# Layer 0's output, up and down GEMMs and layer 1's input GEMM in one program, near and context tokens in turn

### What does this kernel compute?

```python
xl = xl + m_l[2] * rmsnorm(yl @ w_out[i], g_mix_post[i])
hl = modulate(rmsnorm(xl, g_ffn_pre[i]), m_l[3], m_l[4])
xl = xl + m_l[5] * rmsnorm(conv_ffn(hl, w_up[i], conv_w[i], conv_b[i], w_down[i]), g_ffn_post[i])
...  # the same for xc, yc with the context modulation m_c; then, in layer 1:
hl = modulate(rmsnorm(xl, g_mix_pre[i]), m_l[0], m_l[1])
q, k, v = jnp.split(h @ w_in, [cut_q, cut_k], axis=-1)
```

### Which lines change?

`layer0_stage` takes the place of the four calls of `gemm_stage`. Near (g = 0) and context (g = 1) become separate jobs of TensorE, in the order: out near (8 blocks), out context (8), up near (44), down near (8), up context (44), down context (8), in1's key and value blocks near (4), query blocks (8), key and value blocks context (4). w_o0's split parts are kept for both groups, in the space of the hidden tiles; w_up0, w_dn0 and the key and value blocks of w_c are loaded and split once for each group. w_dn0 comes in pieces of 8, 8 and 6 k-tiles. Split weights have three slots in place of two, PSUM six one-bank slots.

x, y and the hidden tiles stay in SBUF; only x2's 130 columns and proj1 are stored. The norm and residual of one group are written into the program orders of the engines between the blocks of the other group: near's between the blocks of out context and of up context, context's between those of up near and of in1. Normalise and scale become one instruction, and the low part of h is computed from the shift (`normalise`, `modulate`, `low_part`). GpSimd masks the ends of h, subtracts the hidden tiles' low parts, and adds three of eight residual tiles.

```diff
+def layer0_stage(nc, net, name="l0"):
+    SIZE, COL0 = (NEAR, CTXN), (0, NEAR)
+    KC = 8
+    D_RUNS = [(a, min(a + KC, FT)) for a in range(0, FT, KC)]
+    RAW, RING, BANKS = 3, 3, 6
+    U_AT = {0: 0, 1: NU + DS * KD}
+    D_AT = {0: NU, 1: 2 * NU + DS * KD}
+    I_AT = {0: 2 * (NU + DS * KD), 1: 2 * (NU + DS * KD) + KVB}
+    POOL_ADDS = (1, 4, 6)
...
+            @block.sync
+                load_weights(0)
+                for k in range(KD):
+                    sp.dma_start(y[0][:, k, :], net.y0_d[k * P:(k + 1) * P, WIN_OFF:WIN_OFF + NEAR]).then_inc(y_in[k], 16)
+                    if 1 <= k < RAW:
+                        load_weights(k)
+                sp.dma_start(y[1][:], net.y0_d.rearrange("(k p) t -> p k t", p=P)[:, :, WIN:QTOK]).then_inc(y_in[KD], 16)
+                for g in range(2):
+                    rows = net.x_near.rearrange("(k p) t -> p k t", p=P)[:, :, COL0[g]:COL0[g] + SIZE[g]]
+                    sp.dma_start(xt[g][:], rows).then_inc(x_in[g], 16)
+                for n in range(RAW, LOADS):
+                    raw_free(sp, n - RAW)
+                    load_weights(n)
...
+            @block.scalar
+                def modulate(g, ci, d):
+                    shift = mod_of(g, ci, d)[1]
+                    act.wait_ge(tn_s[g], KD * ci + d + 1)
+                    act.activation(h_hi[g][:, d, :], two[g][d % 2][:], ACT.Identity, bias=shift).then_inc(hi_s[g], 1)
+                    if ci and not g:
+                        act.activation(query[:, d, :], two[0][d % 2][:, EDGE_AT:EDGE_AT + EDGED], ACT.Identity, bias=shift).then_inc(kept[0], 1)
...
+                def up(g, squares, modulations):
+                    for b in range(NU):
+                        convolve(g, b)
+                        ring_split(U_AT[g] + b + RING)
+                        if b >= 2 and b % 2 == 0:
+                            hid_high(g, b // 2 - 1)
+                        for d in squares(b):
+                            square(1 - g, g, d)
+                        for d in modulations(b):
+                            modulate(1 - g, g, d)
+                    hid_high(g, FT - 1)
...
+                up(0, one_at(4), one_at(17))
+                down(0)
+                up(1, one_at(4), one_at(17))
+                down(1)
...
+            @block.vector
+                def normalise(g, ci, d):
...
+                    dve.scalar_tensor_tensor(two[g][d % 2][:], xt[g][:, d, :], mod_of(g, ci, d)[0], ps_root[g], ALU.mult, ALU.mult).then_inc(tn_s[g], 1)
...
+                for b in range(KD):
+                    if b == 5:
+                        mean_squares(0, 1)
+                    if b == KD - 1:
+                        normals_of_near(0, KD // 2)
+                    add_y(1, 0, b)
+                    for d in {1: (0, 1, 2), 2: (3, 4, 5, 6, 7)}.get(b, ()):
+                        residual(0, 0, d)
+                    for d in {2: (0, 1, 2), 3: (3, 4, 5), 4: (6, 7)}.get(b, ()):
+                        add_x(0, 0, d)
+                    if 4 <= b < 4 + RING:
+                        ring_split(b - 4)
+                normals_of_near(KD // 2, KD)
+
+                def up(g, post, residuals, squares, pre, normals):
+                    for b in range(NU):
+                        taps(g, b)
+                        ring_split(U_AT[g] + b + RING)
+                        if b == post:
+                            mean_squares(1 - g, 2 * g)
+                        for d in residuals(b):
+                            residual(1 - g, g, d)
+                        for d in squares(b):
+                            add_x(1 - g, g, d)
+                        if b == pre:
+                            mean_squares(1 - g, 2 * g + 1)
+                        for d in normals(b):
+                            normalise(1 - g, g, d)
+                        for d in normals(b - 1):
+                            low_part(1 - g, g, d)
...
+                up(0, 1, one_at(3), one_at(5), 14, one_at(17))
+                down(0)
+                up(1, 1, one_at(3), one_at(5), 14, one_at(17))
+                down(1)
...
+            @block.tensor
...
+                for b in range(KD):
+                    out_job(1, b)
+                    if b == 0:
+                        means(0, 0)
+                    if b == 1:
+                        roots(0, 0)
+                    if b == 5:
+                        means(0, 1)
+                    if b == 6:
+                        roots(0, 1)
...
+                up(0, (1, 3, 13, 15))
+                for b in range(KD):
+                    down_job(0, b)
+                up(1, (1, 3, 13, 15))
+                for b in range(KD):
+                    down_job(1, b)
+                for b in range(KVB):
+                    split_job(J_I[0] + b, 0, b, I_AT[0] + b, lambda k: (lo_s[0], KD + k + 1))
+                    if b == 0:
+                        means(1, 2)
+                    if b == 1:
+                        roots(1, 2)
+                    if b == KVB - 1:
+                        means(1, 3)
+                for b in range(QB):
+                    query_job(b)
+                    if b == 1:
+                        roots(1, 3)
+                for b in range(KVB):
+                    split_job(J_I[1] + b, 1, b, I_AT[1] + b, lambda k: (lo_s[1], KD + k + 1))
...
-            gemm_stage(nc, net, "out0", S_NEAR, net.w_o0, ring=ring, started=False, after=(net.w_up0, KD), load=lambda k: [(to, rows(net.y0_d, k)[:, src]) for to, src in near],
-                       close=(0, 0, lambda d: rows(net.x_near, d), net.x1_d, True))
-            gemm_stage(nc, net, "up0", S_NEAR, net.w_up0, ring=ring, after=(net.w_dn0, FT // 2), norm=(0, 1, near_ends, False), ffn=(0, net.hid0_d))
...
+        layer0_stage(nc, net)
```

More of the change, by code:

```diff
@@ L115, in __init__ @@
             ins[n] for n in ("w_o0", "w_up0", "w_dn0", "w_o1", "w_up1", "w_dn1"))
-        self.projn_d, self.proja_d, self.y0_d, self.x1_d, self.hid0_d = (scratch[n] for n in ("projn", "proja", "y0", "x1", "hid0"))
+        self.projn_d, self.proja_d, self.y0_d = (scratch[n] for n in ("projn", "proja", "y0"))
         self.x2_d, self.proj1_d, self.y1_d, self.x3_d, self.hid1_d = (scratch[n] for n in ("x2", "proj1", "y1", "x3", "hid1"))
@@ L1942 @@
 QUERY_BLOCKS = (NAW + KW + VW) // P
-SCRATCH = {"projn": (2 * NAW, TOK), "proja": (ROWS_A, TOK), "y0": (D, QTOK), "x1": (D, T0), "hid0": (DFF, T0), "x2": (D, T0),
+SCRATCH = {"projn": (2 * NAW, TOK), "proja": (ROWS_A, TOK), "y0": (D, QTOK), "x2": (D, EDGED),
            "proj1": (IN_C, T0), "y1": (D, EDGED), "x3": (D, EDGED), "hid1": (DFF, OWN)}
@@ L1965, in trunk @@
         net.x_stored, net.x_stores = ctx.enter_context(nc.semaphore("x_stored")), 0
+        net.x2_out = ctx.enter_context(nc.semaphore("x2_out"))
         net.stored, net.stores = [ctx.enter_context(nc.semaphore(f"stored{r}")) for r in range(4)], [0] * 4
@@ L2004, in trunk @@
             gemm_stage(nc, net, "out1", S_EDGED, net.w_o1, **own, load=net.y1_d, after=(net.w_up1, KD),
-                       close=(1, 0, lambda d: rows(net.x2_d, d)[:, EDGE_AT:EDGE_AT + EDGED], net.x3_d, True))
+                       close=(1, 0, lambda d: rows(net.x2_d, d), net.x3_d, True))
             gemm_stage(nc, net, "up1", S_EDGED, net.w_up1, **own, norm=(1, 1, edged_ends, False), ffn=(1, net.hid1_d), after=(net.w_dn1, FT // 2))
```

408 lines of the change are left out of this document (added).

### What did one profiled run look like?

One profiled execution on the slowest core, in us unless ns is written; L12 is line 12 of the kernel. 1 busy time (PEld: TensorE's weight loads), 2 busy tenths in 40 slices (PEclk: granted clock), 3 DMA queues, 4 the chain that ended last, 5 costly groups with the idle time before them and its releaser, 6 DMA issues. The chain is left out here.

```text
span 1780.0 us, 24516 instructions; the slowest of 8 cores (1750.9 to 1780.0 us)
## 1 busy us (share of the span) xinstructions
PE 1435.0 (81%) x9972; PEld 1287.0 (72%) x9972; DVE 761.3 (43%) x1452; ACT 529.4 (30%) x941; POOL 239.3 (13%) x233
## 2 busy tenths in 40 slices
PE   3699679994798973875839999998799939576978
PEld 2388679883566632665839999998699938466978
DVE  4632462114354537673284544554512162462431
ACT  2330222102333426323233333332521131343310
POOL 0301130001122002221040000000200042221110
PEclk9687779997899975997959999999899959897989
DMA  9621123216798771005223333333712124715984
GB/s 288 218 93 66 49 82 125 81 53 194 253 293 276 226 235 47 1 1 178 85 94 99 100 96 104 94 94 103 229 66 91 65 93 135 206 35 156 306 290 154
DMA packets 100112, 242.57 MB, mean 136 GB/s; under 512 B 10336, under 2 KB 57088, under 8 KB 98848
## 3 DMA queue, kind: packets, MB, share of 16 engines
q1 hardware_dynamic: 70176, 181.00, 32.5%
q10 hardware_dynamic: 23920, 36.18, 6.4%
q0 software_dynamic: 5904, 23.82, 3.4%
HBM read 207.14 MB, written 33.83 MB: 135 GB/s over the span
## 5 line engine op out<-in xcount | busy, mean ns | idle before, releaser
L876 PE MATMUL up_ps<-region,up_w_hi 128*128 128x388 f32 (+1 forms) x1408 | 266.9, 311 | 8.1 <-DVE up_w_lo L654 6.4
L876 PEld LDWEIGHTS up_ps<-region,up_w_hi 128*128 128x128 f32 x1408 | 212.9, 190 | 10.2 <-DVE up_w_lo L654 6.7
L734 DVE SCALAR_TENSOR_TENSOR up_conv<-up_ps,pcol,up_conv 128x387 f32<-128x387 f32 (+2 forms) x264 | 115.8, 480 | 192.8 <-ACT up_conv L624 191.2
L876 PE MATMUL up_ps<-region,up_w_lo 128*128 128x388 f32 x704 | 162.6, 313 | 0.0
L876 PE MATMUL down_ps<-region,down_w_hi 128*128 128x388 f32 x704 | 136.0, 316 | 20.7 <-DVE region L472 15.1
L624 ACT ACTIVATE up_conv<-up_ps,pcol 128x388 f32<-128x388 f32 (+2 forms) x132 | 70.1, 565 | 256.5 <-PE up_ps L876 256.5
L876 PEld LDWEIGHTS down_ps<-region,down_w_hi 128*128 128x128 f32 x704 | 108.6, 193 | 22.1 <-issue 14.7
L876 PEld LDWEIGHTS up_ps<-region,up_w_lo 128*128 128x128 f32 x704 | 108.8, 190 | 0.0
L876 PE MATMUL in_a_ps<-in_a_h_hi,in_a_w_hi 128*128 128x512 f32 (+1 forms) x328 | 82.2, 347 | 23.7 <-DVE in_a_w_lo L654 13.8
L876 PE MATMUL up_ps<-region,ring 128*128 128x130 f32 x704 | 81.3, 279 | 1.2 <-DVE region L685 1.2
L876 PEld LDWEIGHTS up_ps<-region,ring 128*128 128x128 f32 x704 | 81.1, 194 | 1.3 <-issue 1.3
(11 more groups left out here) (351 smaller groups left out, 2711.9 us busy)
## 6 DMA issues: line engine op xcount, KB each, us to landing
ring<-in_w_up SPq DMA_DIRECT2D x88, 512.0 KB, 5.0
na_w_mod<-in_w_mod ACTq DMA_DIRECT2D x23, 1536.0 KB, 9.2
ring<-in_w_dn SPq DMA_DIRECT2D x32, 704.0 KB, 5.4
na_bias<-in_na_bias SPq DMA_DIRECT2D x8, 1280.0 KB, 17.0
w_mod<-in_w_mod SPq DMA_DIRECT2D x6, 1536.0 KB, 20.5
ring_in<-in_w_a SPq DMA_DIRECT2D x17, 512.0 KB, 3.6
ring<-in_w_o SPq DMA_DIRECT2D x16, 512.0 KB, 7.6
scratch_hid<-up_out POOLq DMA_DIRECT2D x22, 322.0 KB, 3.1
```

The lines of the kernel that those rows point to most:

```text
L734: dve.scalar_tensor_tensor(cv[b % 4][:, to], src(ps[b % SLOTS]), tap_of(b, tap), cv[b % 4][:, to], ALU.mult, ALU.add)\
L876: m = pe.matmul(at(b, s, lo - lo % 2, hi - lo), w[:, k * P:(k + 1) * P], h[:, K, a:a + hi - lo], start=(K == 0 and n == 0), stop=(K == kt ...
```

### How long did it take before?

| | us |
|---|---|
| runs: median (lowest to highest) | 1784.36 (1778.03 to 1785.32), 3 runs |
| span of the profiled execution, core 3, the slowest of 8 | 1780.0 |
| spans of the 8 cores | 1750.9 to 1780.0 |
| busy on core 3: TensorE | 1435.0 (81%) |
| VectorE | 761.3 (43%) |
| ScalarE | 529.4 (30%) |
| GpSimd | 239.3 (13%) |

### What happened to the run time?

New time over old: 0.9687, so faster.

| | before | after |
|---|---|---|
| runs, median (lowest to highest), us | 1783.34 (1778.03 to 1785.32) | 1727.39 (1722.18 to 1731.66) |
| ratio, 95% interval | | 0.9687 (0.966 to 0.9714) |
| slowest core's span in the profile | 1780.0 | 1720.4 |
| first to last matmul of this part, mean of 8 cores | 688.8 (685.3 to 691.4) | 638.2 (633.7 to 641.9) |

The account below looks back on a forecast made before the run. TensorE bounds each GEMM, latency the gaps between. Start -3.4, out +9.2, up -7.2, down -26.6, in1 -40.3: 68.3 us off the 1780.0 span gives 1711.7; the median's 4.4 above it makes 1716, range 1688 to 1750.

Parts of the forecast that it names:

- Cost of a matmul: All GEMM stages: matmuls start 0.174 us apart for near and 0.12 for context, so reordering alone costs TensorE nothing.
- The late fourth weight: Out near: the fourth weight, queued on SP behind y of context and both x tensors, comes about 2 us late.
- Out context and the start of near up: Out context 22.8 us of matmuls, 2.9 of means, 2.8 stall; then 10.5 lost before near up.
- The wait for the sums of x: Out context: means of x behind block 5 wait for VectorE, about 13 us where TensorE needs 10.4; stall about 2.8.
- The ring: Context up from block 17: ScalarE and VectorE wait on each other, 4.6 to 5 us against 2.85, 8 blocks, 16 lost.
- The contention step: Context up: GpSimd's subtraction slows VectorE's split from 1.22 to 1.85 us, adding some 0.35 a block.
- A slot's turn: Context down: a weight slot turns round in 0.4 + 4.3 + 2.5 = 7.2 us, three steps take 7.7.
- B: Whole part: stalls mostly covered by ring slots and program order, 38 us become 6; 1684 us; chance 0.12.
- C: Context up: the ScalarE-VectorE ring paces all 44 blocks, not 8, at about 4 us; 1742 us; chance 0.13.
- D: Context's 72 steps: weight loads become the bound, at 10 us a load about 1830 us; chance 0.04.
- E: Joined stage: granted clock 0.81 throughout, as no gap lets it rest; 1780 to 1843 us, middle 1812; chance 0.04.
- F: Between stages: not joined in fact, for instance through an in-order queue, so the gaps stay; 1784 us; chance 0.03.

### Why the prediction held, and where it missed

The forecast was 11 us too low. Its main line, stages bound by TensorE with the gaps between them joined, is what the profile shows, but two of its steps were wrong: the clock behind short waits, and the contention of GpSimd with VectorE. The total is also closer than its terms: against the table, stages came out 17 us over (out near, out context, near down, in1) and 6 us under (near up, context up, context down). And it did not part what closes a gap from what shortens it: with both of near's norms uncovered and the load of in1 held back, 30.6 of the 50.6 us are still gained. Its steps, by the table:

- **Cost of a matmul.** 0.174 and 0.12 held: near down 93.6 (91.9 forecast), context down 62.6 (63.4), context up without norm work 126.7 (125.4).
- **Start and out near.** The start gained 3.0 us on core 3 (3.4 forecast). Out near was put at 39.6 and is 43.4. The late fourth weight was seen and put at about 2; TensorE's timeline of after on core 3 has its wait:

```profile
828.35 0.44 PE L1402 MATMUL l_ps<-l_h_hi,l_hid_hi 128*128 128x388 f32 x1 [2.32 <-DVE l_hid_lo L1145]
```

  With the weight ahead of x the stage takes 39.1, so the weight cost some 3.4 to 4.3, not 2: blocks 2 and 3 take 6.8 and 5.0 us in place of 4.2. The first block, which waits for its k-tiles too, takes 10.1, 5.9 over a full-speed one, where 4 were forecast.
- **Out context and the start of near up** (28.5 + 10.5 + 187.3 = 226.3, measured 230.4). Out context alone is 6.7 over, near up with its start 2.6 under. The wait for the sums of x was put at 2.8 and is 3.7. The term that failed is the clock behind it, which the step left at full speed. Windows of core 3:

```profile
849.60:868.30 18.70, 18.70 (x160) 18.52 (x159) 11.40 (x22) 5.32 (x14) 4.11 (x4) 1.00 0.00 1
868.30:876.00 7.70, 4.04 (x21) 3.82 (x21) 6.40 (x11) 5.25 (x11) 1.14 (x1) 0.76 0.16 47
876.00:884.90 8.90, 7.23 (x48) 6.91 (x47) 4.13 (x7) 2.99 (x6) 0.62 (x4) 0.82 0.46 135
```

- **Context up** (25 us lost, measured 21.2: 150.8 less 126.7 and 2.9 of statistics). The ring is there, with a period of 3.7 to 4.6 us (4.6 to 5 forecast), and TensorE feels it in seven blocks, 21 to 27, not from 17 to 24: the split that VectorE takes in its block b is for TensorE's block b + 3. It costs 9.6 us, not 16. Residuals and the wait for the sums of x cost the other 11.6, not 9, with the lower clock behind that wait (0.79 from 1216 to 1232) again not in the sum. The contention step was wrong: what the earlier trace rows shows for one pair of instructions was carried over to every block, and the split stays at 1.22. With these errors against each other, the nearness of 25 and 21.2 is in part luck.
- **Context down.** A slot's turn of 7.2 us was set against 7.7 for three steps; three steps are 7.9 (3/24 of 63.4), and with two raw tiles the turn measures 6.2.
- **in1** (52.3, measured 57.5). Again the clock: a short wait was priced by its length alone. Windows of core 3 over near's blocks, the queries, the context blocks:

```profile
1387.50:1405.40 17.90, 17.90 (x107) 17.83 (x105) 11.23 (x23) 5.71 (x12) 4.53 (x7) 1.00 0.44 138
1405.40:1429.40 24.00, 19.38 (x138) 18.67 (x136) 8.38 (x21) 5.09 (x13) 4.87 (x9) 0.86 0.53 156
1429.40:1447.00 17.60, 14.42 (x99) 14.25 (x97) 7.19 (x10) 5.69 (x8) 2.32 (x5) 0.81 0.37 122
```

  Four context blocks take 13.7, not 11.4. The waits of 2.67 and 3.18 (forecast 2.3 and 2.8) and those for query weights add the rest.
- **Rivals.** B fell: the stalls are there (1684). C fell: the ring holds seven blocks. D fell at three tiles; at two, context down takes 3.1 us a step, not 2.6. E fell: near down and context down, the densest stretches, stand at 1.00, on all eight cores in the middle of each. The Trainium skill (TensorE: Matmul & The Clock Gate, "Seeing it yourself") would have a die of dense cores at 13/16; the joined stage of this execution doesn't agree, its low values (0.76 to 0.89) stand behind waits. F fell: 1.9 us at most lie between two stages.

### What carries over to other kernels?

Putting one group's norm beside another group's GEMM pays only where the engine that does the norm has time left per block: here 3 to 5.5 us if it is put where VectorE's splits already fill the block, 22 if it goes where they don't. Look also for the one long wait, here 4.5 us for a sum, which with the lower clock behind it cost as much as all of the ring. Look for a chain that passes from ScalarE to VectorE and back within one block, and move one link a block later; both engines look partly idle while it holds. Joining the weight ring over a boundary is cheap and was worth 8 to 9 us, and a short wait of TensorE costs its length plus slower matmuls behind it.

### What was not expected of the hardware?

When GpSimd and VectorE each run an instruction with two inputs in SBUF at once, the one that starts second is the one that is longer. Timeline of after on core 3; in the first pair GpSimd starts first, in the second VectorE:

```profile
865.21 1.03 POOL L1320 TENSOR_TENSOR l_x<-l_x,l_y 128x388 f32<-128x388 f32 x1 [1.03 <-DVE l_y L1179]
865.58 1.09 DVE L1182 TENSOR_TENSOR l_x<-l_x,l_y 128x388 f32<-128x388 f32 x1
...
1293.60 1.22 DVE L1145 TENSOR_TENSOR l_w_lo<-l_raw,l_w_hi 128x1024 fp32r<-128x1024 f32 x1
1293.94 1.47 POOL L1334 TENSOR_TENSOR l_hid_lo<-l_prod,l_hid_hi 128x256 fp32r<-128x256 f32 x1 [3.99 <-ACT l_hid_hi L1070]
```

In the second pair GpSimd ends at 1295.41, 0.59 us behind VectorE's end (1294.82); in the first VectorE ends at 866.67, 0.43 behind GpSimd's (866.24), and the add takes 1.09. Each looks like a wait for the other's end and then its own short run; the 0.43 is a little less than the 0.56 of a VectorE subtraction of the same size at 808.18, with GpSimd idle. The pair of the earlier trace rows is of the first kind, GpSimd first, the split 1.85. The Trainium skill (SBUF — State Buffer, "Who interferes with whom") says that a VectorE instruction with two SBUF inputs contends with a GpSimd one that reads SBUF, and that the shared port pair is an exclusive lock; the pairs here agree. In context up the order of ScalarE's program decides who is first: the copy that releases VectorE's split stands ahead of the one that releases GpSimd. On core 3, 16 of GpSimd's 21 recorded subtractions there start inside a split, which keeps 1.22 to 1.23 us; the one split that starts behind GpSimd's takes 1.39. So nearly all of the price falls on the engine that doesn't count.

GpSimd's subtraction of 2 columns takes 738 ns on the mean and that of 256 takes 1294, both with such waits in them: making its tile smaller frees little.
